# Two-layer hybrid streaming encoder on eight cores: layer 0's tokens rounded before their norm, the bias pieces issued elsewhere, an output tile evacuated by two engines

## The chip, the cores and the metric

The kernel runs as one program on the 8 cores of one Trainium2 chip. Each core does its own share without waiting for the others; cores 0 to 3 are on one die, 4 to 7 on the other. The metric is the device time of the slowest core, in microseconds (us): the median of the runs. In a core, TensorE (PE) multiplies, ScalarE (ACT) rounds and applies functions, VectorE (DVE) and GpSimd (POOL) work elementwise, SyncE (SP) issues the DMAs.

## The reference

One step of an encoder with two layers, for a prompt of 512 tokens (cores 0 to 6, each with its own 192 newest query columns of what it needs) and a sample of 64 new tokens (core 7). Cut to what matters:

```python
for i in range(2):
    h = rmsnorm(x, pre_norm[i])                       # x * rsqrt(mean(x^2) + 1e-6) * gain
    mk, mv = split_cols(rmsnorm(mem, mem_norm[i]) @ w_mem_kv[i], (512, 512))
    if i == 0:   # 12 heads of 128, stick-breaking attention over all keys
        q, k, v, qm, z = split_cols(h @ w_in_a[0], (1536, 1536, 1536, 512, 2048))
        o = sb_prompt(q, k, v)
    else:        # 24 heads of 64 over 3 key heads, window of 128, relative bias, sinks
        q, k, v, qm, z = split_cols(h @ w_in_b[0], (1536, 192, 192, 512, 2048))
        o = swa_core(q, band(k), band(v), bias, key_valid, sink)
    om = mem_attend(qm, mk, mv)                       # 4 heads over 256 memory tokens
    x = x + rmsnorm((concat(o, om) * silu(z)) @ w_out[i], post_norm[i])
```

D_MODEL is 1024, everything is float32. Outputs are x and the new keys and values of every kind.

## The kernel before

A branch on the core's number picks one of two instruction streams, `prompt` (cores 0 to 6) and `sample` (core 7, smaller work). Each engine's stream is written out by hand in the order in which it runs. PE is kept fed by the other four.

**Weights of layer 0.** They come as 94 tiles of 128x1024 float32 (512 KB each, numbered w0 to w93, `RING_TILES`), 8 blocks of 128 columns, one for each k, the eighth of D_MODEL that PE contracts. SP loads them into a ring of six (`load_tile`, L535); tile w waits until PE has done with tile w-6. On the prompt cores each is split into two parts, so that PE can multiply in its fast rounded format without losing accuracy: ScalarE copies the high part (`split_hi`, L1155), then VectorE or GpSimd subtracts to get the low part (`split_lo`: VectorE L1433 for the tiles in `vector_lo`, GpSimd L685 for the rest). Tokens are split alike, and PE multiplies hi with hi, hi with lo and lo with hi. The sample core multiplies float32 as it is.

**Order of layer 0.** Memory keys and values (`mem_project(0)`, w0 to w7: four key tiles, four value tiles), values v of all heads for g = 0 to 3 (w8 to w15, 16 PSUM tiles), gate of the memory part zm (w16 to w19), memory query qm (w20 to w23), key of head 0 (w24), then twelve heads, whose keys, queries and gates take three tiles each, until w63; the output projection out m = 0 to 7 (w64 to w79; the last eight, w72 to w79, feed out 4 to 7), memory keys and values of layer 1 (w80 to w87), norm, first tiles of layer 1. Raw pairs (1 MB each, `load_raw`, L586) are the float32 weights of layer 1, loaded to slots of their own, three of them (`early_raw`) between the head tiles w42, w46 and w50.

**The norm of the tokens before.** ScalarE squares x, VectorE sums the squares (`sum_x`, L1403 to L1406), PE adds over the partitions (`norm_sum`), ScalarE makes the reciprocal root in PSUM, and VectorE scales x by gain and root in four blocks of 128 tokens (`scale_block`, L1417). Only then ScalarE rounds a block (L1211) and VectorE subtracts (`rest_block`, L1425). v's PSUM tiles are copied out as they are (L1493), the key of a head too (L1526); queries and gates are two PSUM halves that are added while scaling (`add_halves`, L1515, L1516).

**Bias pieces.** Layer 1's relative bias is a small table that is spread to 12 pieces in DRAM, each a copy from DRAM to DRAM of 96 KB in rows of 768 bytes (L622), issued by SP right behind w20, w23, ..., w53. They are read back in layer 1.

**Output projection.** An out tile is one PSUM bank with a high and a low half, 192 columns each; the four banks are used in turn. VectorE copies the low-numbered half (L1645) and adds the other (L1646), ScalarE squares the result (L1158), VectorE sums the squares (L1366). Between them both engines split w73 to w84: VectorE does the low parts here, GpSimd none. ScalarE rounds layer 1's memory (L1173) after out 2, VectorE subtracts (`mem_rest`, L1394) after out 4.

**Layer 1** follows `layer1_order`, a list of steps over units of window heads: project x, score s, normalise n, turn t, weigh v; then out1 in two halves.

## Time and profile before

| | |
|---|---|
| runs, median | 480.96 us |
| runs, lowest | 480.49 us |
| the profiled execution | 480.64 us, of it the span of its slowest core, core 1: 479.0 us |
| spans of cores 0 to 7 | 467.3, 479.0, 478.8, 475.6, 475.8, 478.2, 469.0, 461.6 us |
| PE busy on core 1 | 437.8 us (91%) |
| DVE, ACT, POOL busy | 277.8, 182.7, 152.9 us |
| DMA | 86.27 MB, mean 180 GB/s |

A core's span runs from its first to its last instruction; 1.6 us of the execution lie outside. A row of a timeline is: start, duration, engine, source line, operation, output tile <- input tiles, shape, how many instructions of the kind in a row; in square brackets how long the engine had been idle and what released it. `w_in` is a weight tile as it landed, `w_hi` and `w_lo` its parts, `h` the tokens as PE reads them, `mh_hi` and `mh_lo` the memory tokens, `u` the gated attention output.

### The profile page before, as it was taken

What the parts mean: (1) busy time and instruction counts of PE and PEld (TensorE: products, weight loads), DVE (VectorE), ACT (ScalarE), POOL (GpSimd) and SP (SyncE); (2) the same over time, 40 slices, a digit from 0 to 9 for tenths busy, and PEclk for the clock granted to TensorE, in tenths of its full rate; (3) what the DMA queues carried; (4) which work ended last, traced back from release to release, by engine and by line L of the source; (5) the groups of instructions that cost most, each with busy time, mean ns of one, the idle gap of its engine ahead of it and who ended that gap; (6) DMA issues with size and microseconds to landing.
All of it is one profiled execution on the core that took longest, in us unless ns stands there. A gap on an engine that the chain in (4) does not pass through costs nothing.

```text
span 479.0 us, 8611 instructions; the slowest of 8 cores (461.6 to 479.0 us)
## 1 busy us (share of the span) xinstructions
PE 437.8 (91%) x3066; PEld 397.3 (83%) x3066; DVE 277.8 (58%) x513; ACT 182.7 (38%) x291; POOL 152.9 (32%) x68
## 2 busy tenths in 40 slices
...
GB/s 160 302 270 186 103 91 89 89 169 157 261 20 97 47 217 144 111 181 225 180 139 104 132 98 96 123 135 169 321 216 221 336 325 346 284 360 346 324 1 28
DMA packets 28556, 86.27 MB, mean 180 GB/s; under 512 B 5348, under 2 KB 8476, under 8 KB 28380
## 3 DMA queue, kind: packets, MB, share of 16 engines
...
q14 instruction: 21, 0.17, 0.1%
...
## 4 chain that ended last, share of the span: by engine, by line
PE 75%; DVE 10%; DMA 5%; issue 3%; ACT 3%; SPq 1%; POOL 0%; DVEq 0%; ACTq 0%; POOLq 0%
PE ps L704 74%; DMA prompt_w_in<-weights 4%; DVE prompt_w_lo L1433 2%; PE ps L707 1%; DMA prompt_mem_tok<-mem 1%; DVE prompt_mh_lo L1394 1%; ACT prompt_prob L1341 1%; ACT prompt_w_hi L1155 1%; DVE prompt_x_sq L1405 1%; DVE prompt_bias L1714 1%; DVE prompt_yT L1381 1%; DVE prompt_carry L1605 1%; POOL prompt_w_lo L685 0%; DVE prompt_stat L1771 0%; ACT prompt_prob L1224 0%
## 5 line engine op out<-in xcount | busy, mean ns | idle before, releaser
L685 POOL TENSOR_TENSOR prompt_w_lo<-prompt_w_in,prompt_w_hi 128x1024 fp32r<-128x1024 f32 x64 | 152.7, 2410 | 176.3 <-ACT prompt_w_hi L1155 99.0
L704 PE MATMUL ps<-prompt_h,prompt_w_hi 128*128 128x384 f32 (+1 forms) x448 | 137.6, 379 | 6.1 <-POOL prompt_w_lo L685 6.1
L1155 ACT ACTIVATE prompt_w_hi<-prompt_w_in 128x1024 fp32r<-128x1024 f32 x88 | 90.9, 1051 | 69.8 <-DMA prompt_w_in<-weights 69.7
L704 PE MATMUL ps<-prompt_h,prompt_w_lo 128*128 128x192 f32 (+1 forms) x352 | 102.8, 292 | 0.0
L704 PEld LDWEIGHTS ps<-prompt_h,prompt_w_hi 128*128 128x128 f32 x448 | 84.9, 192 | 13.6 <-issue 6.3
L704 PEld LDWEIGHTS ps<-prompt_h,prompt_w_lo 128*128 128x128 f32 x352 | 68.5, 195 | 4.2
L704 PE MATMUL ps<-prompt_w_hi,prompt_h 128*128 128x256 f32 x384 | 70.0, 284 | 1.0 <-DVE prompt_mem_v L1462 1.0
L704 PEld LDWEIGHTS ps<-prompt_w_hi,prompt_h 128*128 128x128 f32 x384 | 60.1, 192 | 1.5 <-issue 1.5
L704 PE MATMUL ps<-prompt_w_lo,prompt_h 128*128 128x256 f32 x192 | 54.3, 283 | 0.0
L704 PEld LDWEIGHTS ps<-prompt_w_lo,prompt_h 128*128 128x128 f32 x192 | 36.8, 192 | 0.0
L704 PE MATMUL ps<-prompt_u,prompt_w_hi 128*128 128x384 f32 x128 | 36.8, 360 | 0.0
L704 PE MATMUL ps<-prompt_w,prompt_h 128*64 128x256 f32 (+4 forms) x320 | 35.7, 358 | 0.0
L1433 DVE TENSOR_TENSOR prompt_w_lo<-prompt_w_in,prompt_w_hi 128x1024 fp32r<-128x1024 f32 x24 | 32.2, 1363 | 4.3 <-ACT prompt_w_hi L1155 3.7
L704 PEld LDWEIGHTS ps<-prompt_w,prompt_h 128*64 128x64 f32 (+1 forms) x320 | 24.2, 142 | 10.1 <-issue 1.8
L704 PE MATMUL ps<-prompt_u,prompt_w_lo 128*128 128x192 f32 x128 | 32.0, 250 | 0.0
L1493 DVE COPY prompt_sb_v<-ps 128x256 f32<-128x256 f32 x24 | 9.9, 420 | 36.7 <-PE ps L704 36.1
L704 PE MATMUL ps<-prompt_mh_hi,prompt_w_hi 128*128 128x256 f32 x64 | 18.1, 313 | 14.3 <-ACT prompt_w_hi L1155 13.7
L1272 ACT ACTIVATE prompt_sb_e<-ps 128x704 f32<-128x704 f32 x12 | 9.1, 759 | 49.6 <-PE ps L704 49.6
L704 PEld LDWEIGHTS ps<-prompt_mh_hi,prompt_w_hi 128*128 128x128 f32 x64 | 13.8, 215 | 14.6 <-issue 14.6
L704 PEld LDWEIGHTS ps<-prompt_u,prompt_w_lo 128*128 128x128 f32 x128 | 24.4, 191 | 0.0
L704 PEld LDWEIGHTS ps<-prompt_u,prompt_w_hi 128*128 128x128 f32 x128 | 24.0, 188 | 0.1
L704 PE MATMUL ps<-prompt_w_hi,prompt_mh_hi 128*128 128x256 f32 x64 | 19.2, 300 | 4.2 <-DVE prompt_w_lo L1433 4.2
...
## 6 DMA issues: line engine op xcount, KB each, us to landing
...
```

The source lines that it names most:

```text
L685: G.tensor_tensor(w_lo[:, s, :, :], w_in[:, s, :, :], w_hi[:, s, :, :].bitcast(F32), ALU.subtract).then_inc(S("w_lo_done"), 1)
L704: return nc.tensor.matmul(out, lhs, rhs, start=start, stop=True, skip_group_check=True)
L707: return nc.tensor.transpose(out, in_, ident[0:rows, 0:rows])
L1155: A(w_hi[:, w % RING, :, :], w_in[:, w % RING, :, :], ACT.Copy).then_inc(S("w_hi_done"), 1)
L1272: A(e[:, :], flat[:, 0:SB], ACT.Exp).then_inc(S("a_done"), 1)
L1341: A(prob1[:, c % 2, t, 0:KEYS], prob1[:, c % 2, t, 0:KEYS], ACT.Exp, bias=stat[:, s, 1, t:t + 1], accum_out=stat[:, s, 2, t:t + 1])
L1381: return V.scalar_tensor_tensor(out=dst[:, k, :], in0=src[:, k, :], scalar=gains[:, g, l, k:k + 1], in1=r, op0=ALU.mult, op1=ALU.mult)
L1394: i = V.scalar_tensor_tensor(out=mh_lo[:, k, :], in0=mt[:, k, :], scalar=gains[:, 2, l, k:k + 1], in1=mh_hi[:, k, :].bitcast(F32), op0=ALU ...
L1405: chain(V.tensor_tensor(x_sq[:, k, :], x_sq[:, k, :], x_sq[:, k + 1, :], ALU.add))
L1433: V.tensor_tensor(w_lo[:, s, :, :], w_in[:, s, :, :], w_hi[:, s, :, :].bitcast(F32), ALU.subtract).then_inc(S("w_lo_done_v"), 1)
L1493: done(V.tensor_copy(vtok[:, t, g * 2 * P:(g + 1) * 2 * P], ps[:, bank(name), 0:2 * P]), name)
L1605: V.tensor_tensor(carry[:, KEYS + CHUNK:2 * KEYS], e[:, 512 + CHUNK:512 + KEYS], e[:, 384:512], ALU.add)
```

## The change

1. **Start.** SP loads w0 first, then the memory, w1 to w3, the constants, w4, w5, and x last, its parts behind w5, w6 and w7. ScalarE rounds x times gain for each k without the norm (`round_x`), VectorE subtracts (`rest_x`). The norm is applied where PSUM is emptied: v by a column `rs_tok` for each token, keys, queries and gates by a row `rs`, so `add_halves` is three instructions in place of two. `scale_block`, `rest_block` and L1211 are gone. PE sums the squares after the first two v tiles (`norm_tokens`). The low parts of w1 to w11 are VectorE's (before: of w1, w3, w5, w7), so GpSimd does w0 and w12 on.
2. **Bias pieces** are issued behind w36, w38, ..., w58, inside the heads. The sample core's past keys and values from head 2 on are issued two tiles earlier.
3. **Output projection.** ScalarE copies the half, VectorE only adds. ScalarE's order for each m is now copy, memory, two high parts, squares; `mem_rest(1, .)` is done at m = 3 and 4, one half each.
4. **One more early raw pair**, behind w74, after the last head's gate.
5. **Layer 1.** A unit's n comes behind the next projection and its turn, and out1's second halves wait for fewer units before their first k.

```diff
-            self.early_raw = [T_HEAD + 14, T_HEAD + 18, T_HEAD + 22] + []
+            self.early_raw = [T_HEAD + 14, T_HEAD + 18, T_HEAD + 22, T_OUT0 + 2 * EARLY_OUT + 2]
-        self.vector_lo = [] if past else [1, 3, 5, 7] + list(range(T_OUT0 + EARLY_OUT, RING_TILES))
+        self.vector_lo = [] if past else list(range(1, T_V + 4)) + list(range(T_OUT0 + EARLY_OUT, RING_TILES))
...
         if i in turns:
             order.append(turns[i])
+        order += [("n", u) for u in scored]
...
             if u == scored[0]:
                 order.append(gates[1])
-            order.append(("n", u))
...
-            t, rest = divmod(w - (T_V + sh.ring + 6), 3)
+            t, rest = divmod(w - (T_HEAD + 8), 2)
             if rest == 0 and 0 <= t < SWT:
...
+        def norm_tokens():
+
+            pe.wait_ge(S("ln_done"), 1)
+            pe.wait_ge(S("bias_sb"), 1)
+            pe.wait_ge(S("sq_summed"), 2)
+            mm(ps[:, NORM_BANK, 0:NK], ones, rs[:, 0:NK], True)
+            for t in range(sh.vblocks):
+                i = mm(ps[:, O_BANK, 2 * P + t:2 * P + t + 1], rs[:, t * P:(t + 1) * P], ones[:, 0:1], t == 0)
+            i.then_inc(S("sum_done"), 1)
...
-                if c or g in (0, 1):
-                    pair_step_done(pe, ("v", i), "free")
+            for u, (g, _) in enumerate(units):
+                if g in ((2,) if c else (0, 1)):
+                    pair_step_done(pe, ("v", u), "free")
...
+        def round_x(q):
+
+            if sh.past:
+                return
+            act.wait_ge(S(f"x_in{q}"), 16)
+            for k in range(q * KT // 4, (q + 1) * KT // 4):
+                A(h[:, k, 0, :], x_tok[:, k, :], ACT.Copy, scale=gains[:, 0, 0, k:k + 1]).then_inc(S("tok_hi"), 1)
...
         for m in range(KT):
-            moved(act, ("out", m))
-            squares(y_sq[:, m, :], yT[:, m, :])
+            if not sh.past:
+                projected(act, ("out", m))
+                A(yT[:, m, :], ps[:, bank(("out", m)), 0:NQ], ACT.Copy).then_inc(S("y_copied"), 1)
             if m == 2:
                 round_mem(1, 0)
                 round_mem(1, 1)
             if m < KT - 2:
                 for w in range(T_OUT0 + RING + 3 + 2 * m, T_OUT0 + RING + 3 + 2 * m + 2):
                     split_hi(w)
+            moved(act, ("out", m))
+            squares(y_sq[:, m, :], yT[:, m, :])
...
-            chain(V.tensor_scalar(dst, ps[:, b, 0:NQ], scale, None, ALU.mult))
-            done(V.scalar_tensor_tensor(out=dst, in0=ps[:, b, NQ:2 * NQ], scalar=scale, in1=dst, op0=ALU.mult, op1=ALU.add), name)
+            if not sh.past:
+                chain(V.tensor_copy(dst, ps[:, b, NQ:2 * NQ]))
+                chain(V.tensor_tensor(ps[:, b, 0:NQ], ps[:, b, 0:NQ], dst, ALU.add))
+            done(V.scalar_tensor_tensor(out=dst, in0=ps[:, b, 0:NQ], scalar=scale, in1=rq, op0=ALU.mult, op1=ALU.mult), name)
...
-            chain(V.tensor_copy(yT[:, m, :], ps[:, b, 0:NQ]))
+            dve.wait_ge(S("y_copied"), m + 1)
             done(V.tensor_tensor(yT[:, m, :], ps[:, b, NQ:2 * NQ], yT[:, m, :], ALU.add), ("out", m))
             if 0 < m < KT - 1:
                 for c in range(2):
                     split_lo(T_OUT0 + 2 * EARLY_OUT + 2 * (m - 1) + c)
```

**The order on the engines.** Three places. VectorE's start before, from the second low part of a weight tile to the first block's rest (`x_sq` and `rstd` are the sums of x's squares, `mem_kT` the memory keys as they are emptied from PSUM):

```order
L1433 TENSOR_TENSOR prompt_w_lo<-prompt_w_in,prompt_w_hi 128x1024
L1456 TENSOR_TENSOR prompt_mem_kT<-ps,prompt_mem_rstd 128x256 x2
L1433 TENSOR_TENSOR prompt_w_lo<-prompt_w_in,prompt_w_hi 128x1024
L1405 TENSOR_TENSOR prompt_x_sq<-prompt_x_sq 128x512
L1406 TENSOR_TENSOR prompt_rstd<-prompt_rstd,prompt_x_sq 128x512
L1456 TENSOR_TENSOR prompt_mem_kT<-ps,prompt_mem_rstd 128x256 x2
L1405 TENSOR_TENSOR prompt_x_sq<-prompt_x_sq 128x512
L1406 TENSOR_TENSOR prompt_rstd<-prompt_rstd,prompt_x_sq 128x512
L1433 TENSOR_TENSOR prompt_w_lo<-prompt_w_in,prompt_w_hi 128x1024
L1417 SCALAR_TENSOR_TENSOR prompt_x_tok<-prompt_x_tok,prompt_gains,ps 128x128 x16
L1425 TENSOR_TENSOR prompt_h<-prompt_x_tok,prompt_h 128x8x128
```

VectorE at the same place of the changed kernel, from the low parts of w2 to w5 to those of w8 and w9 (`prompt_h<-prompt_x_tok` is now `rest_x`, L1460, two k's at a time):

```order
L1468 TENSOR_TENSOR prompt_w_lo<-prompt_w_in,prompt_w_hi 128x1024 x4
L1490 TENSOR_TENSOR prompt_mem_kT<-ps,prompt_mem_rstd 128x256 x4
L1503 COPY prompt_bias_rows<-ps 24x255
L1460 SCALAR_TENSOR_TENSOR prompt_h<-prompt_x_tok,prompt_gains,prompt_h 128x512 x2
L1468 TENSOR_TENSOR prompt_w_lo<-prompt_w_in,prompt_w_hi 128x1024
L1460 SCALAR_TENSOR_TENSOR prompt_h<-prompt_x_tok,prompt_gains,prompt_h 128x512 x2
L1468 TENSOR_TENSOR prompt_w_lo<-prompt_w_in,prompt_w_hi 128x1024
L1496 TENSOR_SCALAR prompt_mem_v<-ps,prompt_mem_rstd 128x256
L1460 SCALAR_TENSOR_TENSOR prompt_h<-prompt_x_tok,prompt_gains,prompt_h 128x512 x2
L1496 TENSOR_SCALAR prompt_mem_v<-ps,prompt_mem_rstd 128x256
L1460 SCALAR_TENSOR_TENSOR prompt_h<-prompt_x_tok,prompt_gains,prompt_h 128x512 x2
L1468 TENSOR_TENSOR prompt_w_lo<-prompt_w_in,prompt_w_hi 128x1024 x2
```

The scaling and the sum of squares no longer stand ahead of the tokens' rest; eight subtractions of 128x512 and four more low parts do. ScalarE in the output projection before, from w71's and w72's high parts on (`y_sq<-yT` are the squares of an out tile):

```order
L1155 ACTIVATE prompt_w_hi<-prompt_w_in 128x1024 x2
L1158 ACTIVATE prompt_y_sq<-prompt_yT 128x192
L1155 ACTIVATE prompt_w_hi<-prompt_w_in 128x1024 x2
L1158 ACTIVATE prompt_y_sq<-prompt_yT 128x192
L1155 ACTIVATE prompt_w_hi<-prompt_w_in 128x1024 x2
```

and in the changed kernel (`yT<-ps` is the copy of a half, on which VectorE's add waits):

```order
L1182 ACTIVATE prompt_w_hi<-prompt_w_in 128x1024 x2
L1327 ACTIVATE prompt_yT<-ps 128x192
L1182 ACTIVATE prompt_w_hi<-prompt_w_in 128x1024 x2
L1185 ACTIVATE prompt_y_sq<-prompt_yT 128x192
L1327 ACTIVATE prompt_yT<-ps 128x192
L1182 ACTIVATE prompt_w_hi<-prompt_w_in 128x1024 x2
L1185 ACTIVATE prompt_y_sq<-prompt_yT 128x192
```

The copy of out 1 now stands behind the high parts of w73 and w74. VectorE there, from the adds of out 0 and out 1 on, in the changed kernel (L1677 is the add, L1468 the low parts, first of w72 and w73):

```order
L1677 TENSOR_TENSOR prompt_yT<-ps,prompt_yT 128x192 x2
L1468 TENSOR_TENSOR prompt_w_lo<-prompt_w_in,prompt_w_hi 128x1024 x2
L1677 TENSOR_TENSOR prompt_yT<-ps,prompt_yT 128x192
L1468 TENSOR_TENSOR prompt_w_lo<-prompt_w_in,prompt_w_hi 128x1024 x2
L1413 TENSOR_TENSOR prompt_rstd<-prompt_y_sq 128x192
```

The low parts stand behind the add of the out tile ahead of them, as before, but the add now waits for ScalarE. SP's stream before has a bias piece between each three weight tiles from w20 on:

```order
L535 DMA prompt_w_in<-weights 128x1024 x5
L622 DMA bias_full<-bias_rows 128x1x192
L535 DMA prompt_w_in<-weights 128x1024 x3
L622 DMA bias_full<-bias_rows 128x1x192
L535 DMA prompt_w_in<-weights 128x1024 x3
L622 DMA bias_full<-bias_rows 128x1x192
L579 DMA out_mk<-prompt_mem_kT 128x1024
```

and the changed one, at the same place and at the output projection:

```order
L536 DMA prompt_w_in<-weights 128x1024 x11
L579 DMA out_mk<-prompt_mem_kT 128x1024
L580 DMA out_mv<-prompt_mem_v 128x1024
L536 DMA prompt_w_in<-weights 128x1024 x10
L625 DMA bias_full<-bias_rows 128x1x192
...
L541 DMA prompt_mem_tok<-mem 128x1024 x2
L536 DMA prompt_w_in<-weights 128x1024 x3
L586 DMA prompt_w_3_100<-weights 128x2x1024
L536 DMA prompt_w_in<-weights 128x1024 x13
```

No bias piece is left among the tiles of zm and qm, and a raw pair of 1 MB stands between w74 and w75.

## Rows read from the trace of the kernel before

**Rows 1.** The waits of PE on core 1: released by, total us, times, longest.
```profile
PE ps L704 <- ACT prompt_w_hi L1155: 13.7, 1, 13.7
...
PE ps L707 <- DVE prompt_z_tok L1734: 1.6, 1, 1.6
...
PE ps L704 <- DVE prompt_u L1795: 1.0, 1, 1.0
```

**Rows 2.** Timeline of ScalarE on core 1, in the start.
```profile
10.59 1.71 ACT L1173 ACTIVATE prompt_mh_hi<-prompt_mem_tok,prompt_gains 128x256 fp32r<-128x256 f32 x4 [1.27 <-DMA prompt_mem_tok<-mem]
...
22.95 1.06 ACT L1155 ACTIVATE prompt_w_hi<-prompt_w_in 128x1024 fp32r<-128x1024 f32 x1 [1.45 <-DMA prompt_w_in<-weights]
```

**Rows 3.** Timeline of VectorE on core 1, in the start.
```profile
29.16 0.76 DVE L1456 TENSOR_TENSOR prompt_mem_kT<-ps,prompt_mem_rstd 128x256 f32<-128x256 f32 x2 [3.60 <-ACT prompt_mem_rstd L1165]
...
31.18 0.69 DVE L1405 TENSOR_TENSOR prompt_x_sq<-prompt_x_sq 128x512 f32<-128x512 f32 x1
...
38.33 3.36 DVE L1433 TENSOR_TENSOR prompt_w_lo<-prompt_w_in,prompt_w_hi 128x1024 fp32r<-128x1024 f32 x1
```

**Rows 4.** Timeline of PE on core 1: norm's sum, third value tile, first v tile.
```profile
38.55 1.10 PE L704 MATMUL ps<-prompt_rstd,prompt_consts 128*128 128x512 f32 x2 [1.00 <-DVE prompt_rstd L1406]
...
41.94 0.55 PE L704 MATMUL ps<-prompt_w_hi,prompt_mh_hi 128*128 128x256 f32 x1 [2.29 <-DVE prompt_w_lo L1433]
...
49.16 0.29 PE L704 MATMUL ps<-prompt_w_hi,prompt_h 128*128 128x256 f32 x1
```

**Rows 5.** Chain that ended last, core 1: 14 v tiles of 24 matmuls each.
```profile
56.04 40.56 PE ps L704 x336
```

**Rows 6.** L1506, first instruction behind v, on cores 0, 1 and 2.
```profile
L1506 DVE CAST prompt_sb_mask_r<-prompt_sb_mask_in x1: 517/517/517, 94.7 to 94.7; 128x704 fp32r<-128x704 f32 x1
...
L1506 DVE CAST prompt_sb_mask_r<-prompt_sb_mask_in x1: 517/517/517, 97.0 to 97.0; 128x704 fp32r<-128x704 f32 x1
...
L1506 DVE CAST prompt_sb_mask_r<-prompt_sb_mask_in x1: 515/515/515, 95.5 to 95.5; 128x704 fp32r<-128x704 f32 x1
```

**Rows 7.** L1526, the keys of the heads emptied, on cores 0, 1 and 2.
```profile
L1526 DVE COPY prompt_sb_kT<-ps x12: 682/683/692, 118.0 to 302.7; 128x512 f32<-128x512 f32 x12
...
L1526 DVE COPY prompt_sb_kT<-ps x12: 681/683/692, 129.6 to 314.3; 128x512 f32<-128x512 f32 x12
...
L1526 DVE COPY prompt_sb_kT<-ps x12: 680/684/691, 126.2 to 310.9; 128x512 f32<-128x512 f32 x12
```

**Rows 8.** Timelines of SP, ScalarE and PE on core 1, at w21.
```profile
97.89 0.46 SPq L535 DMA_DIRECT2D prompt_w_in<-weights  x1
...
110.32 1.06 ACT L1155 ACTIVATE prompt_w_hi<-prompt_w_in 128x1024 fp32r<-128x1024 f32 x1 [7.36 <-DMA prompt_w_in<-weights]
...
114.01 0.66 PE L704 MATMUL ps<-prompt_h,prompt_w_hi 128*128 128x384 f32 x1 [6.08 <-POOL prompt_w_lo L685]
```

**Rows 9.** Stretches of core 1: busy of PE, PEld, DVE, ACT, POOL; clock, DMA share, GB/s.
```profile
106.00:109.00 3.00, 1.94 (x14) 1.71 (x12) 1.20 (x4) 0.00 (x0) 0.00 (x0) 1.00 0.13 43
...
115.00:119.00 4.00, 4.00 (x17) 4.00 (x17) 0.33 (x1) 0.00 (x0) 3.52 (x2) 0.50 0.15 51
...
338.20:348.00 9.80, 9.80 (x71) 9.74 (x70) 7.40 (x13) 6.77 (x11) 0.00 (x0) 1.00 0.86 296
```

**Rows 10.** Timelines of VectorE, ScalarE and PE on core 1, at out 0 to 4.
```profile
339.50 0.36 DVE L1646 TENSOR_TENSOR prompt_yT<-ps,prompt_yT 128x192 f32<-128x192 f32 x1
341.53 2.48 DVE L1433 TENSOR_TENSOR prompt_w_lo<-prompt_w_in,prompt_w_hi 128x1024 fp32r<-128x1024 f32 x2 [1.67 <-ACT prompt_w_hi L1155]
...
343.33 1.06 ACT L1155 ACTIVATE prompt_w_hi<-prompt_w_in 128x1024 fp32r<-128x1024 f32 x1 [0.65 <-DMA prompt_w_in<-weights]
344.30 0.34 ACT L1158 ACTIVATE prompt_y_sq<-prompt_yT 128x192 f32<-128x192 f32 x1
...
345.87 1.06 ACT L1155 ACTIVATE prompt_w_hi<-prompt_w_in 128x1024 fp32r<-128x1024 f32 x1 [0.22 <-DMA prompt_w_in<-weights]
...
342.90 0.41 PE L704 MATMUL ps<-prompt_u,prompt_w_hi 128*128 128x384 f32 x1
```

More of the change, by code:

```diff
@@ L202, in layer1_order @@
     turns = {i + 1: (x + "t", g) for i, (x, g) in enumerate(OWN) if x != "out1"}
-    order = []
+    order, scored = [], []
     for i, x in enumerate(OWN[:-2]):
@@ L360, in emit @@
     rs_mem = take("mem_rstd", [MEM + MT])
+    rs_tok = take("token_rstd", [sh.vblocks])
+    rq = rs[:, K0:NK]
     mk = take("mem_kT", [MH, MEM])
@@ L612, in sync @@
             if w == RING and not sh.past:
+                load_x(1)
+            if w == RING + 1 and not sh.past:
+                load_x(2)
                 load_x(3)
@@ L632, in sync @@
             for hd in range(SBH):
-                if sh.past and w == T_HEAD + 2 + 3 * hd + (7 if hd >= 2 else 0):
+                if sh.past and w == T_HEAD + 2 + 3 * hd + (5 if hd >= 2 else 0):
                     load_past(hd)
@@ L1412, in scale_block @@
[L1412 to L1426 removed]
+                dve.wait_ge(S("tok_hi"), sh.tok_before[l] + k + 1)
@@ new lines, in rest_x @@
+        def rest_x(q):
+            quarter = range(q * KT // 4, (q + 1) * KT // 4)
+            if sh.past:
+                dve.wait_ge(S(f"x_in{q}"), 16)
+                for k in quarter:
+                    V.tensor_scalar(h[:, k, :], x_tok[:, k, :], gains[:, 0, 0, k:k + 1], None, ALU.mult).then_inc(S("tok_lo"), 1)
+            else:
+                for k in quarter:
+                    dve.wait_ge(S("tok_hi"), KT + k + 1)
+                    V.scalar_tensor_tensor(out=h[:, k, 1, :], in0=x_tok[:, k, :], scalar=gains[:, 0, 0, k:k + 1],
+                                           in1=h[:, k, 0, :].bitcast(F32), op0=ALU.mult, op1=ALU.subtract).then_inc(S("tok_lo"), 1)
```

222 lines of the change are left out of this document (107 added, 115 removed).

## The prediction

> **What bounds the kernel now.** I read the page's busy times first (table above): PE 91% busy, nothing else above 58%, so only what PE waits for, and PE's own work, counts. The second view is the list of PE's waits [rows 1]: 13.7 us in one piece at the start, before anything has landed, and two short ones in layer 1 that this change touches (1.6 us for z_tok, 1.0 us for u). The third are timelines where PE waits. In the start VectorE is late: it works in a row from 29 to 58 us, one low part beside GpSimd takes 3.36 us where a pair takes 2.48 elsewhere [rows 3, 10], and PE waits 1.00 and 2.29 us for it, so v begins at 49.16 [rows 4]. Around w21 PE waits 6.08 us: the tile was issued at 97.89, right behind a bias piece, and ScalarE gets it only at 110.32, 12.4 us later [rows 8], while the DMA engines are 13% busy [rows 9]. Afterwards PE runs at a granted clock of 0.50, 1.2 GHz in place of 2.4 [rows 9]. The fourth view compares cores, since each runs free and the slowest counts. From the end of v (L1506) to head 0's key (L1526) core 0 takes 118.0 - 94.7 = 23.3 us, core 1 129.6 - 97.0 = 32.6, core 2 126.2 - 95.5 = 30.7 [rows 6, 7]. The streams are the same; core 0 had no such stall, and it ends at 467.3 against 479.0. In the output projection PE hardly waits, with little to spare: VectorE has w72's low part half way through 341.53 to 344.01, and PE starts out 4 with it at 342.90 [rows 10].
>
> **The start.** w0 goes first and the memory second. The second 512 KB landed at about 10.5 before (ScalarE starts on it at 10.59 [rows 2]), and PE started at 13.7 [rows 1], ScalarE having rounded eight k's and w0 first, VectorE four k's after. Now one rounded k is enough: first matmul near 11.1, 2.6 us earlier. The memory keys' root came at 29.1 [rows 3]; 2.6 earlier is 26.5. From there VectorE is the bound. Its list, as the order shows: 4 keys at 0.38 [rows 3], 1.5; the bias table 0.4; eight `rest_x` of 128x512, a shape not in the trace: two inputs of that size are added in 0.69 [rows 3], I take 0.73, 5.8; four low parts at 1.24 [rows 10], 5.0; two value tiles at 0.4, 0.8. Sum 13.5, so 40.0, and with a microsecond for handing over, v begins at 41.0. Landings do not bind: w5, now eighth, arrives as w3 did, near 22.9 [rows 2], x from then on. v is 16 tiles at 40.56/14 = 2.90 [rows 5], 46.4; `norm_tokens` puts into it what took 1.10 at 38.55 [rows 4] and four small ones, 2.1 together. v ends at 89.5. On core 1 it ended at about 96.6 (56.04 + 40.56): 7.1 gained, so L1506 stands at 89.9 on every core: 4.8 gained on core 0, 7.1 on core 1, 5.6 on core 2. Bounds of `rest_x`: at 0.69 v begins 0.3 earlier; at the 1.24 of a 128x1024 it begins 4 us later.
>
> The additions that stay inside: `add_halves` costs VectorE some 0.46 us more, 32 times, but VectorE is 58% busy and in the heads has idle time between its pieces. If that cover were missing it would be 12 x 0.9 = 11 us; I take 0. v's emptying is the same length.
>
> GpSimd's absence from the start has a rule behind it. In the trace a low part took 3.36 us beside GpSimd and 1.24 without [rows 3, 10]. The Trainium skill, SBUF — State Buffer, section Who interferes with whom, says that a VectorE instruction with two SBUF inputs contends with a GpSimd instruction that reads SBUF; by it the new start runs at undisturbed lengths, and the trace agrees with 3.36 against 1.24. Without this my list would be 4 x 2.1 = 8 us longer.
>
> **The bias pieces.** They leave zm and qm. If they are what held w21, core 1 loses the 32.6 - 23.3 = 9.3 us, core 2 7.4, core 0 nothing. For it: the transfers before it are quick, the DMA is 13% busy in the gap (it is not bandwidth), and a late tile shows right behind a piece. The Trainium skill, DMA: Bandwidth & Descriptors, section Why a DMA increments its semaphore by 16 and not by 1, says that a DMA is split over the largest number up to 16 that divides the slowest dimension of both sides; a piece has an outer dimension of 2, so it would fill two of 16 rings and the next tile's share there waits. The 13% of [rows 9] agrees with it (2 of 16 is 12.5%). In the heads the pieces come one for two tiles. There a tile is issued when PE has done with the one six before, and a head of three tiles takes (314.3 - 129.6)/11 = 16.8 us [rows 7], so six tiles are some 33 us from issue to use. A tile as late as w21 (12.4 us), with the 3.7 us that its two parts took there until PE went on [rows 8], fits in. I take 0 there.
>
> **The output projection.** This costs. VectorE's low part of w72 stands behind the add of out 1, the add behind ScalarE's copy, the copy behind the high parts of w73 and w74 and the squares of out 0 (orders above). w74 lands at 343.3 [rows 10]; high part to 344.39, squares to 344.7, copy to 345.05, add 0.36 to 345.45 and the low part to 346.6. PE wants it at 342.9: 3.7 us. Before, the add of out 1 was done at 339.86 [rows 10]. Then the raw pair: 1 MB at 296 GB/s [rows 9] is 3.5 us of DMA between w74 and w75; with share 0.86 little is free, w75 and w76 come some 3.1 us later, w76 at 348.9 and not 345.8 [rows 10]. Out 5's low part waits for copy 2, behind w76's high part and squares: 350.0, 350.4, 350.7, add 351.2, low part 352.4, where PE is ready at 342.9 + 3.7 + 4.5 = 351.1 (an out tile is 32 matmuls, of which 71 take 9.80 us [rows 9], 4.5): 1.3 us. Out 6: copy 3 stands behind 3.3 us of memory rounds and two high parts, 356.8, low part 358.4; PE ready at 356.9: 1.5. Those behind it lose next to nothing. Sum 6.5 lost. Bounds: 2 (if the tail, where PE waits for VectorE anyway, takes up what VectorE's shorter list saves, eight copies of 0.36), and 10 (3.7 us idle as at w21 lets the clock fall, and 7 us at half speed cost 3.5). The pair itself brings nothing: PE waits for no raw pair before.
>
> **Layer 1.** The order takes z_tok out from behind n, 1.0 of the 1.6 us; another unit's n now stands behind a gate and costs 0.6; out1's second half no longer waits for u, 1.0. Sum -1.1 with small change [rows 1].
>
> **Sum,** spans of the profiled execution: core 0 467.3 - 4.8 + 6.5 - 1.1 = 467.9; core 1 479.0 - 7.1 - 9.3 + 6.5 - 1.1 = 468.0; core 2 478.8 - 5.6 - 7.4 + 6.5 - 1.1 = 471.2. Core 5 (478.2) had the same stall and is near core 2. The slowest is 471.2, 1.6 lie outside: 472.8, and as the profiled execution (480.64) is 0.3 below the median, **473**.
>
> **Rivals.**
> *Output projection hidden* (0.27). ScalarE's and VectorE's new coupling is bounded at 2 us by the tail above: 473 - 4.5 = 468.5. For it: before, PE waited for VectorE behind it too, and a late PE has later tiles ready. Against it: the add's wait is at out 4, ahead of anything that can be saved.
> *Clock or start worse* (0.17). The stall takes the granted clock to 0.50, +3.5 us, or `rest_x` takes 1.24, +4: 477. For it, the 0.50 behind w21's wait [rows 9].
> *The change does not do what it says* (0.07). w21 is late for another cause. Then core 1 keeps its 9.3: 479.0 - 7.1 + 6.5 - 1.1 = 477.3, core 2 478.6, so 480.
> *Slower* (0.04). Pieces inside the heads hold tiles there. A tile that comes 30 us after its issue (33 less its rounding) stops PE; one stall of w21's kind is 9.3 us. From two on the slowest core it is 473 + 18.6 = 491.6, beyond 2%. Speaks for it: a piece now comes every second tile, so trickle may add up on two rings: w21 took 12.4 us to land [rows 8], and a piece now comes each 2 x 5.6 = 11.2 us. Against it: nine of the twelve pieces were among the head tiles before, one for three, and the eleven heads take 184.7 us on cores 0, 1 and 2 alike [rows 7].
>
> **How the numbers follow.** My forecast, 473 with its own range of 471 to 475, has 0.45. The range 466.5 to 478.5 leaves out the slower rival, the one in which nothing helps, and the ends of the others. Two per cent, about what a measurement here can tell, are 471.3 and 490.6. Faster: the hidden stall, 0.27, and a quarter of the forecast's: 0.38. Slower 0.04. Within 0.58.
>
> **What would show it.** First matmul near 11; v begins at 41 and L1506 stands near 90 on all cores; L1526 23.3 us later on cores 1 and 2 too, with no wait for w21; a wait of PE for VectorE's low part of 3 to 4 us at out 4, and about 1 at out 5 and 6; no z_tok wait. Wrong would be: waits of PE for ScalarE's high parts in the heads, v beginning beyond 44, or no wait at out 4.

## The result, and the profile after

| | before | changed |
|---|---|---|
| median, 3 runs each | 480.96 us | 475.79 us |
| lowest | 480.49 us | 474.62 us |
| slowest core's span, profiled | 479.0 us (core 1) | 474.1 us (core 3) |

The ratio is 0.9876, with a 95% interval of 0.9844 to 0.9908: faster by 1.2%, within the 2% that a verdict asks for. A fourth run of each kernel (533.22 and 487.61 us) fell in a slower state of the chip, in which cores of one die show a lower granted clock; it and others like it are left out of all times and ratios here. The forecast was 473 (ratio 0.983), its range 466.5 to 478.5, with "within 2%" the likeliest at 0.58. The total came out within 3 us, just outside the narrow range of 471 to 475. It is made of steps of which one was missed altogether and one was too small, and the slowest core is another than the one I named.

First all cores' spans of the changed kernel:

```profile
core 0: 471.3 us, clock 0.985
core 1: 472.3 us, clock 0.984
core 2: 472.2 us, clock 0.986
core 3: 474.1 us, clock 0.986
core 4: 471.4 us, clock 0.987
core 5: 467.3 us, clock 0.995
core 6: 469.5 us, clock 0.987
core 7: 458.0 us, clock 0.990
```

The spread over the prompt cores is 7 us where it was 12: the stall at w21, which cores 0 and 6 had been spared, is gone. The waits of PE on core 1, to be held against [rows 1]:

```profile
PE ps L707 <- ACT prompt_mh_hi L1207: 12.4, 1, 12.4
PE ps L707 <- DVE prompt_w_lo L1468: 6.8, 4, 4.6
PE ps L707 <- DVE prompt_rstd L1413: 1.8, 1, 1.8
PE ps L710 <- DVE prompt_prob L1585: 1.1, 1, 1.1
PE ps L707 <- DVE prompt_carry_lo L1644: 0.9, 3, 0.3
PE ps L710 <- DVE prompt_y_tok L1831: 0.8, 1, 0.8
```

GpSimd's 6.1 us are gone, and VectorE's low parts have one wait of 4.6 us, which the kernel before did not have. The end of v (now L1538) and the keys (now L1557) on cores 1 and 2, to be held against [rows 6, 7]:

```profile
L1538 DVE CAST prompt_sb_mask_r<-prompt_sb_mask_in x1: 519/519/519, 90.6 to 90.6; 128x704 fp32r<-128x704 f32 x1
...
L1557 DVE TENSOR_TENSOR prompt_sb_kT<-ps,prompt_rstd x12: 678/683/691, 113.8 to 299.4; 128x512 f32<-128x512 f32 x12
...
L1538 DVE CAST prompt_sb_mask_r<-prompt_sb_mask_in x1: 518/518/518, 89.0 to 89.0; 128x704 fp32r<-128x704 f32 x1
...
L1557 DVE TENSOR_TENSOR prompt_sb_kT<-ps,prompt_rstd x12: 681/682/692, 112.3 to 299.3; 128x512 f32<-128x512 f32 x12
```

The first instruction behind v starts at 90.6 and 89.0 (predicted 89.9); from there to head 0's key it is 23.2 and 23.3 us (predicted 23.3, before 32.6 and 30.7). But the eleven heads, which took 184.7 us on every core, take 185.6 and 187.0. The output projection on core 1, ScalarE, VectorE and PE, to be held against [rows 10]:

```profile
328.09 1.06 ACT L1182 ACTIVATE prompt_w_hi<-prompt_w_in 128x1024 fp32r<-128x1024 f32 x1
330.19 1.06 ACT L1182 ACTIVATE prompt_w_hi<-prompt_w_in 128x1024 fp32r<-128x1024 f32 x1 [1.04 <-DMA prompt_w_in<-weights]
331.15 0.35 ACT L1185 ACTIVATE prompt_y_sq<-prompt_yT 128x192 f32<-128x192 f32 x1
331.40 0.31 ACT L1327 ACTIVATE prompt_yT<-ps 128x192 f32<-128x192 f32 x1
...
331.82 0.36 DVE L1677 TENSOR_TENSOR prompt_yT<-ps,prompt_yT 128x192 f32<-128x192 f32 x1 [3.27 <-ACT prompt_yT L1327]
332.09 2.35 DVE L1468 TENSOR_TENSOR prompt_w_lo<-prompt_w_in,prompt_w_hi 128x1024 fp32r<-128x1024 f32 x2
...
333.45 0.66 PE L707 MATMUL ps<-prompt_u,prompt_w_hi 128*128 128x384 f32 x1 [4.61 <-DVE prompt_w_lo L1468]
```

This is the predicted chain in the predicted order: high parts of w73 and w74, squares of out 0, copy of out 1, add, low part, PE. The low part is VectorE's 3.27 us of idleness late. The matmul behind it takes 0.66 us; one of its shape takes 0.36 at the full clock. Stretches of core 1 with the granted clock in the column behind POOL:

```profile
329.00:333.00 4.00, 0.00 (x0) 0.00 (x0) 1.18 (x2) 1.68 (x4) 0.00 (x0) 0.75 0.92 286
333.00:338.00 5.00, 4.55 (x17) 4.58 (x18) 1.44 (x2) 2.07 (x3) 0.00 (x0) 0.52 0.72 272
338.00:342.00 4.00, 4.00 (x28) 3.81 (x28) 2.89 (x4) 4.00 (x12) 0.00 (x0) 1.00 0.59 175
```

So the wait is paid twice over, once idle and again at 1.2 GHz: 17 matmuls begin in the 5 us behind it, and 28 in the 4 us after.

### The profile page after: what moved, and what is told of

The parts are those of the page before. It is cut to its first block, busy times and chain, and to the rows that moved or that the text cites. A ratio compares the mean times of both kernels' runs of the same rounds, so it can differ in the third digit from the quotient of the medians.

```text
span 474.1 us, 8718 instructions; the slowest of 8 cores (458.0 to 474.1 us)
## 1 busy us (share of the span) xinstructions
PE 438.9 (93%) x3074; PEld 396.8 (84%) x3074; DVE 282.8 (60%) x512; ACT 185.9 (39%) x306; POOL 135.3 (29%) x61
## 4 chain that ended last, share of the span: by engine, by line
PE 75%; DVE 9%; DMA 7%; issue 4%; ACT 3%; SPq 0%; DVEq 0%; ACTq 0%
PE ps L707 73%; DMA prompt_w_in<-weights 5%; PE ps L710 2%; DMA prompt_mem_tok<-mem 2%; DVE prompt_w_lo L1468 2%; DVE prompt_sig L1565 1%; ACT prompt_mh_hi L1207 1%; DVE prompt_carry L1642 1%; DVE prompt_sig L1566 1%; DVE prompt_sb_e L1625 1%; DVE prompt_sp_lo L1638 1%; DVE prompt_yT L1428 1%; ACT prompt_prob L1268 0%; DVE prompt_carry_lo L1644 0%; DVE prompt_sp_hi L1637 0%
## 5 line engine op out<-in xcount | busy, mean ns | idle before, releaser
L688 POOL TENSOR_TENSOR prompt_w_lo<-prompt_w_in,prompt_w_hi 128x1024 fp32r<-128x1024 f32 x57 | 135.1, 2397 | 181.4 <-ACT prompt_w_hi L1182 102.5
L707 PE MATMUL ps<-prompt_h,prompt_w_hi 128*128 128x384 f32 (+1 forms) x448 | 134.4, 373 | 0.0
L707 PEld LDWEIGHTS ps<-prompt_h,prompt_w_hi 128*128 128x128 f32 x448 | 83.2, 188 | 7.2
L707 PEld LDWEIGHTS ps<-prompt_h,prompt_w_lo 128*128 128x128 f32 x352 | 66.9, 190 | 4.3
L707 PE MATMUL ps<-prompt_u,prompt_w_hi 128*128 128x384 f32 x128 | 39.9, 380 | 5.2 <-DVE prompt_w_lo L1468 5.2
L1468 DVE TENSOR_TENSOR prompt_w_lo<-prompt_w_in,prompt_w_hi 128x1024 fp32r<-128x1024 f32 x31 | 37.5, 1242 | 0.6 <-ACT prompt_w_hi L1182 0.5
L1524 DVE TENSOR_SCALAR prompt_sb_v<-ps,prompt_token_rstd 128x256 f32<-128x256 f32 x24 | 11.4, 482 | 36.4 <-PE ps L707 33.6
L707 PEld LDWEIGHTS ps<-prompt_u,prompt_w_hi 128*128 128x128 f32 x128 | 25.6, 200 | 5.9 <-issue 5.8
L1565 DVE TENSOR_SCALAR prompt_sig<-prompt_sig 128x192 f32<-128x192 f32 x12 | 22.3, 1859 | 6.5 <-ACT prompt_sig L1319 6.5
L707 PEld LDWEIGHTS ps<-prompt_u,prompt_w_lo 128*128 128x128 f32 x128 | 26.0, 203 | 0.0
L707 PEld LDWEIGHTS ps<-prompt_mh_hi,prompt_w_hi 128*128 128x128 f32 x64 | 13.1, 211 | 13.1 <-issue 12.4
```

The source lines that it names most:

```text
L688: G.tensor_tensor(w_lo[:, s, :, :], w_in[:, s, :, :], w_hi[:, s, :, :].bitcast(F32), ALU.subtract).then_inc(S("w_lo_done"), 1)
L707: return nc.tensor.matmul(out, lhs, rhs, start=start, stop=True, skip_group_check=True)
L1468: V.tensor_tensor(w_lo[:, s, :, :], w_in[:, s, :, :], w_hi[:, s, :, :].bitcast(F32), ALU.subtract).then_inc(S("w_lo_done_v"), 1)
L1524: done(V.tensor_scalar(vtok[:, t, g * 2 * P:(g + 1) * 2 * P], ps[:, bank(name), 0:2 * P], rs_tok[:, t:t + 1], None, ALU.mult), name)
L1565: chain(V.tensor_scalar(sigma, sigma, 1.0, None, ALU.add))
```

## The experiments

Every ratio is to the kernel before, on the same chip. "Best so far" is defined in the sixth. A time such as "z 0 to z 10" runs on PE, from the last matmul of head 0's gate to that of head 10's; "out 3 to out 7" and "out 3 to the last memory key" are read in the same way, the latter being layer 1's last memory key tile.

**1. Only the bias pieces moved.** The kernel before with

```diff
-            t, rest = divmod(w - (T_V + sh.ring + 6), 3)
+            t, rest = divmod(w - (T_HEAD + 8), 2)
```

> The kernel before with one edit: the twelve bias pieces are issued behind w36, w38, ..., w58. Theory (the pieces hold w21): PE's 6.1 us wait for w_lo near w21 and the low clock behind it are gone, L1506 to L1526 is 23.3 us on every core, so core 1 ends near 469.8, core 2 near 471.5, core 5 near 470.5; slowest 471.5, ratio to before 0.985. Inside the heads nothing is lost: L1526 runs over 184.7 us as before. Rival (w21 is late for another reason): cores 1 to 5 keep 30 to 33 us there, ratio 1.00. Rival (pieces in the heads hold tiles): PE waits for high parts between w36 and w58.

Measured 476.9 us, ratio 0.9877 [0.9829, 0.9926]. L1506 and L1526 on core 1:

```profile
L1506 DVE CAST prompt_sb_mask_r<-prompt_sb_mask_in x1: 517/517/517, 94.7 to 94.7; 128x704 fp32r<-128x704 f32 x1
...
L1526 DVE COPY prompt_sb_kT<-ps x12: 678/684/692, 118.0 to 304.0; 128x512 f32<-128x512 f32 x12
```

The stall is gone: 23.3 us. w21 lands 4.3 to 6.4 us after its issue on the seven prompt cores. Before, it was 10.6 to 12.4 us on cores 1 to 5, but only 5.6 and 7.1 on cores 0 and 6, though a piece stood ahead of it there too; why those two were spared no run shows. The move of twelve small DMAs alone gives the whole measured gain, so the rest of the change, which shortens the start by 6 us, nets nothing. The gain is smaller than expected (ratio 0.985): the slowest core is core 2 with 475.3, where v happened to end 1.8 us later than before, and on five cores the granted clock is 0.89 to 0.90 from out 7 to the last memory key. In the heads there is a small price that I had put at nothing: 186.0 us and not 184.7 on core 1; in PE's list there is a wait of 0.5 us for a query's values (L1516) that the kernel before does not have. Cores 3, 4 and 6 kept 184.7 and have no such wait.

**2. The pieces back at their old place,** in the changed kernel.

```diff
-            t, rest = divmod(w - (T_HEAD + 8), 2)
+            t, rest = divmod(w - (T_V + sh.ring + 6), 3)
```

> The changed kernel with the bias pieces back behind w20, w23, ..., w53. Theory: the stall at w21 comes back on cores 1 to 5 with 7 to 9 us, since PE's slack there is that of before; the slowest, core 3, ends near 474.1 + 7.1 = 481, ratio to before 1.00: the pieces are then worth more than the whole of the measured gain. Rival: with the earlier start SP is ahead and the stall is gone anyway, ratio 0.988 as the changed kernel.

Measured 485.22 us, ratio 1.0058 [1.0033, 1.0083]: slower than the kernel before by 0.6%. The wait is back, now on core 0 too, which ends at 483.4:

```profile
PE ps L707 <- POOL prompt_w_lo L688: 8.4, 2, 6.9
```

It is not tied to a core: here w21 lands after 10.5 to 13.3 us on cores 0, 2, 4 and 5, and after 6.0 to 8.3 on cores 1, 3 and 6, of which 1 and 3 had the stall in the kernel before.

**3. All pieces in two DMAs of another shape,** in the kernel before: at w20, one for each half of the partitions.

```diff
-                src = bass.AP(a["bias_rows"].tensor, 2 * t * REL + CHUNK - 1, [[REL, 2], [-1, CHUNK], [1, KEYS]])
-                sp.dma_start(a["bias_full"][:, t, :].rearrange("(h q) k -> h q k", h=2), src).then_inc(S("bias_full"), 16)
...
+                if t == 0:
...
+                    for h in range(2):
+                        src = bass.AP(a["bias_rows"].tensor, h * REL + CHUNK - 1, [[2 * REL, SWT], [-1, CHUNK], [1, KEYS]])
+                        sp.dma_start(a["bias_full"][h * CHUNK:(h + 1) * CHUNK, :, :].rearrange("q t k -> t q k"), src).then_inc(S("bias_full"), 16)
```

> The kernel before, with all bias pieces in two DMAs behind w20 (one for each half of the partitions), whose slowest dimension is 12 in place of 2: the same bytes in the same rows of 768 bytes. Theory (a piece's rows lie on as many of the 16 engines as the slowest dimension allows): 128 rows for each of 12 engines where a piece had 64 for each of two, so w21 is about twice as late, 17 us and not 8.7, once, with the DMA share near 0.75 in the gap and not 0.13; core 1 then ends near 479 + 9 = 488. Rival (rows of 768 bytes go at a fixed rate for the core, whatever engines): twelve times a piece, about 100 us late, above 560.

Measured 494.17 us, a single run; cores 0 to 6 span 479.0 to 492.6 in it. On core 3, the slowest, ScalarE gets w21, issued at 97.19, at 120.31, and PE waits 17.7 us; the DMA share in a stretch of the gap (last column but one) is 0.88:

```profile
110.00:115.00 5.00, 0.00 (x0) 0.00 (x0) 0.00 (x0) 0.00 (x0) 0.00 (x0) 0.50 0.88 197
```

23.1 us from issue to ScalarE, where it was 12.4 behind one piece on core 1 [rows 8]. The 3.7 us that the expectation took off is the time of a tile's two parts and not a landing. A weight tile lands after 4.6 us (median of the page), so the lateness is 18.5 us and was 7.8: 2.4 times for twelve times the bytes. On the other six cores w21 lands after 14.5 to 20.9 us. At a fixed rate for rows of 768 bytes it would have been some 94 us. The Trainium skill, DMA: Bandwidth & Descriptors, section Why a DMA increments its semaphore by 16 and not by 1, lets a DMA use as many engines as the largest number up to 16 that divides the slowest dimension, 2 or 12 here; the shares 0.13 [rows 9] and 0.88 agree with it in kind, though 12 of 16 would be 0.75 (weight tiles are under way beside it). One rival is left: a fixed 7.8 us for each such DMA would give 15.6 for two, which also lies in the range of the cores. Only the DMA share speaks against it.

**4. The old output projection** in the changed kernel, with the raw pair kept: both engines' lists there as before.

```diff
-                A(yT[:, m, :], ps[:, bank(("out", m)), 0:NQ], ACT.Copy).then_inc(S("y_copied"), 1)
...
-            dve.wait_ge(S("y_copied"), m + 1)
+            chain(V.tensor_copy(yT[:, m, :], ps[:, b, 0:NQ]))
...
```

> The changed kernel with the output projection as before: VectorE copies the half and adds, ScalarE's squares stand ahead of the two high parts, both halves of the memory's rest at m = 4. The raw pair behind w74 stays. Theory (VectorE's low part of w72 waits for ScalarE's copy, and the low clock follows the wait): PE's wait of 3 to 5 us at out 4 goes and the clock stays at 2.4 GHz, from out 3 to out 7 18.2 us and up to 1.5 more for the raw pair, where it is 24 to 27; the slowest core ends 5 to 7 us earlier, near 468, ratio 0.975. Rival (the tail waits for VectorE anyway): mk(1,2) is not earlier by more than 1 us, ratio 0.986.

Measured 474.39 us, ratio 0.9844 [0.9795, 0.9893]: no difference to the changed kernel that is clear of noise, and nearer the rival's 0.986 than the expected 0.975. From out 3 to out 7 the clock is at 2.4 GHz throughout on five of the seven cores (0.93 in the mean on cores 3 and 5) and out 4 takes 4.6 to 5.8 us again, but PE still waits for low parts, on core 1 in five places:

```profile
PE ps L707 <- DVE prompt_w_lo L1465: 6.6, 5, 1.6
```

Out 3 to out 7 took 20.7 to 24.3 us, not the 20 I expected: the raw pair costs more where PE is not already late.

**5. Only the raw pair taken out** of the changed kernel.

```diff
-            self.early_raw = [T_HEAD + 14, T_HEAD + 18, T_HEAD + 22, T_OUT0 + 2 * EARLY_OUT + 2]
+            self.early_raw = [T_HEAD + 14, T_HEAD + 18, T_HEAD + 22] + []
```

> The changed kernel without the fourth early raw pair. From out 3 to layer 1's last memory key the changed kernel takes 38.0 to 42.0 us over its cores, the kernel before 31.5 to 35.4, and the version with the old output projection but with the pair 36.0 to 38.2. Theory (two causes that overlap: VectorE's wait for ScalarE's copy at out 4, and the pair's 3.5 us of DMA ahead of w75): out 4's wait of 3 to 5 us stays, the waits at out 5 to 7 go, 2 to 3 us less, 36 to 39. Rival (the pair is the whole loss): 32 to 33. Rival (the copy is the whole loss): 38 to 42 as it was. Layer 1 shows no new wait for a raw pair.

Measured 476.65 us, ratio 0.9872 [0.9838, 0.9906]: no difference to the changed kernel. On core 1 the wait at out 4 stays (4.9 us), and out 3 to the last memory key is 38.5 to 44.9 us over the cores: the rival that the copy is the whole loss holds, as long as the copy is there.

**6. Both.** Old projection and no fourth pair; start, bias pieces and layer 1 of the change. This is "best so far".

> The changed kernel with the output projection as before and without the fourth early raw pair: start, bias pieces and layer 1 of the change, the rest of before. Theory: the two together are the whole loss there, so out 3 to the last memory key takes 32 to 34 us as before, no wait above 1 us at out 4 to 7, the granted clock stays at 2.4 GHz there; the slowest core ends near 467, ratio to before 0.970, which beats both kernels. Rival: part of the loss has moved into the tail, where PE waits for VectorE, 35 us and more, ratio 0.98.

Measured 469.06 us, ratio 0.9723 [0.9704, 0.9742]: 2.8% below the kernel before, and by the ratios 1.5% (some 7 us) below the changed one. Out 3 to the last memory key takes 32.6 to 33.9 us. The stretch of the projection on core 1 of the changed kernel, of 4, 5 and of this one:

```profile
324.00:352.00 28.00, 22.69 (x141) 21.93 (x140) 13.46 (x21) 15.55 (x27) 0.00 (x0) 0.88 0.73 246
```

```profile
324.00:352.00 28.00, 24.26 (x166) 23.45 (x165) 17.24 (x31) 15.41 (x24) 0.00 (x0) 1.00 0.86 284
```

```profile
324.00:352.00 28.00, 22.66 (x143) 22.04 (x142) 14.15 (x23) 16.11 (x28) 0.00 (x0) 0.88 0.65 214
```

```profile
324.00:352.00 28.00, 26.46 (x193) 26.29 (x192) 21.95 (x36) 18.67 (x28) 0.00 (x0) 1.00 0.78 233
```

In the same 28 us PE begins 141, 166, 143 and 193 matmuls (the four stand at nearly the same place: out 3 ends at 326.9 to 328.7). The two causes overlap: taking out the pair is worth 2 matmuls beside the copy and 27 without it. The means over the prompt cores say the same: out 3 to the last memory key takes 40.3, 37.5, 41.3 and 33.3 us, and 32.9 in the kernel before.

**7. The copies of out 0 and out 1 ahead of the high parts,** no fourth pair.

```diff
-            if not sh.past:
-                projected(act, ("out", m))
-                A(yT[:, m, :], ps[:, bank(("out", m)), 0:NQ], ACT.Copy).then_inc(S("y_copied"), 1)
+            for m2 in ((0, 1) if m == 0 else (m,) if m > 1 else ()) if not sh.past else ():
+                projected(act, ("out", m2))
+                A(yT[:, m2, :], ps[:, bank(("out", m2)), 0:NQ], ACT.Copy).then_inc(S("y_copied"), 1)
```

> The changed kernel without the raw pair, and with ScalarE's copies of out 0 and out 1 both ahead of the high parts of w73 and w74; the other copies stay where they are. Theory (what counts is not who copies but what stands ahead of the copy): the wait at out 4 falls from 3 to 5 us to under 1 and the clock stays up; out 5 and 6 wait some 1.5 us each, since copy 2 stands behind w76 and copy 3 behind the memory rounds; out 3 to the last memory key 35 to 36 us, ratio to before 0.976. Rival (the hand-over between the engines is what costs): out 4 waits as before, ratio above 0.98.

Measured 473.48 us, ratio 0.9815 [0.9796, 0.9834]. Out 4 takes 4.5 to 6.2 us where it took 7.9 to 12.6: the wait was not the hand-over but what stood ahead of the copy. The wait moved on to out 5, as expected, but is larger: PE's longest wait on cores 0, 1 and 5 is 2.0 to 2.7 us and not 1.5. On cores 0, 3, 4 and 5 the clock from out 3 to out 7 is 0.93 in the mean, and out 5 takes 8.4 to 9.0 us there, against 6.3 to 6.8 on the other three. The whole misses the expected 0.976. In this order ScalarE is not a place for that copy.

**8. Two instructions for a query or gate, not three.** The middle one, the addition, is left out on the prompt cores.

```diff
             if not sh.past:
                 chain(V.tensor_copy(dst, ps[:, b, NQ:2 * NQ]))
-                chain(V.tensor_tensor(ps[:, b, 0:NQ], ps[:, b, 0:NQ], dst, ALU.add))
```

> The changed kernel without the middle one of the three instructions that empty a query or gate on the prompt cores (the second half is copied but not added, so the products of that half are left out). In the changed kernel z 0 to z 10 takes 139.8 to 141.3 us where it took 139.1, and z 11 to out 0 16.9 where it took 15.8: 3.1 us that I had put at 0. Theory (the three instructions stand in VectorE's chain between a gate and what PE waits for): with two of them, as before, these are 139.1 to 139.5 and 15.9. Rival (GpSimd, the bias pieces or the key's multiplication do it): they stay at 140 to 141.3 and 16.9.

The one time, 474.98 us, decides nothing; on cores 0 to 5 z 0 to z 10 takes 139.0 to 140.1 us and z 11 to out 0 15.8 to 16.4. The third instruction is what the heads lost. How, one group of VectorE's lines shows, between 150 and 300 us on core 2, of the kernel before and of the changed one:

```profile
L1534 DVE TENSOR_SCALAR prompt_sig<-prompt_sig 128x192 f32<-128x192 f32 x9 | 15.0, 1670 | 5.1 <-ACT prompt_sig L1275 5.1
```

```profile
L1565 DVE TENSOR_SCALAR prompt_sig<-prompt_sig 128x192 f32<-128x192 f32 x10 | 24.1, 2415 | 5.9 <-ACT prompt_sig L1319 5.9
```

An addition of 1 to 128x192 numbers takes 2.42 us, as long as GpSimd's low part, 2.40 (the median of L688). Before, it was 1.67. VectorE and GpSimd on core 2 of the changed kernel, at one of these additions:

```profile
177.34 2.46 DVE L1565 TENSOR_SCALAR prompt_sig<-prompt_sig 128x192 f32<-128x192 f32 x1 [0.56 <-ACT prompt_sig L1319]
...
172.60 7.08 POOL L688 TENSOR_TENSOR prompt_w_lo<-prompt_w_in,prompt_w_hi 128x1024 fp32r<-128x1024 f32 x3 [7.31 <-DVE prompt_carry_lo L1644]
```

The addition ends at 179.80, 0.12 us after the low parts at 179.68. On core 2 all eleven additions of the changed kernel's heads 0 to 10 end 0.12 us after a low part, and so do all eleven of the kernel before. What differs is the start: in the changed kernel ten of them begin as a low part begins and wait for the whole of it; before, they began at other places in it and took 0.28 to 2.49 us.

**9. The exponential of the gate in PSUM,** in the best so far: ScalarE writes it to an idle bank, VectorE adds from there.

```diff
-            A(sig[:, :], z_sb[:, :], ACT.Exp, scale=-1.0).then_inc(S("sig_exp"), 1)
+            A(sig[:, :] if sh.past else ps[:, NORM_BANK, 0:NQ], z_sb[:, :], ACT.Exp, scale=-1.0).then_inc(S("sig_exp"), 1)
...
-            chain(V.tensor_scalar(sigma, sigma, 1.0, None, ALU.add))
+            chain(V.tensor_scalar(sigma, sigma if raw is None else raw, 1.0, None, ALU.add))
```

> The best version so far (start, bias pieces and layer 1 of the change, output projection and raw pairs of before; ratio to before 0.9723), with ScalarE's exponential of a head's gate written to an idle PSUM bank, from where VectorE adds 1 to it. In the changed kernel this addition of 128x192 takes 2.42 us in the heads on core 2 (1.67 before, 0.25 at its shortest), as long as one low part on GpSimd. Theory (the third instruction of a gate's emptying moves this addition into GpSimd's low part, and its input and output in SBUF let it be held up): from PSUM it takes 0.4 us or less, z 0 to z 10 falls from 141.2 to 139.1 us and z 11 to out 0 stays at 16.9 or falls to 15.8; the slowest core ends 2 to 3 us earlier, ratio 0.967. Rival (only the instruction's own 0.46 us counts): the addition gets short and the heads stay at 141.

Measured 467.23 us, ratio 0.9697 [0.9664, 0.9729]. The same instruction:

```profile
L1562 DVE TENSOR_SCALAR prompt_sig<-ps 128x192 f32<-128x192 f32 x10 | 3.6, 358 | 5.6 <-ACT ps L1319 5.6
```

0.36 us. z 0 to z 10 is 139.0 us on cores 0 and 2, 139.9 to 141.9 on the others, z 11 to out 0 is 15.8 everywhere. So the old length of the heads, 139.1, is to be had with all three instructions in place. What cores 1, 3, 4 and 5 have above it, 0.8 to 1.3 us, is as much as four cores had in experiment 1, and PE has the same wait for a query's values there (L1544, 0.7 to 0.9 us; 2.2 on core 6); that it is the bias pieces here too was not tried. The expected 0.967 lies in the interval. By the medians the gain over the best so far is 1.8 us, but the two intervals overlap; what is clear of noise is the heads.

**10. ScalarE copies the gate's half,** in the best so far.

```diff
+                projected(act, ("z", hd))
+                A(z_sb[:, :], ps[:, bank(("z", hd)), NQ:2 * NQ], ACT.Copy).then_inc(S("z_copied"), 1)
...
-            add_halves(("z", hd), z_sb[:, :], 1.0)
...
+                zb = ps[:, bank(("z", hd)), 0:NQ]
+                dve.wait_ge(S("z_copied"), hd + 1)
+                chain(V.tensor_tensor(zb, zb, z_sb[:, :], ALU.add))
+                done(V.scalar_tensor_tensor(out=z_sb[:, :], in0=zb, scalar=1.0, in1=rq, op0=ALU.mult, op1=ALU.mult), ("z", hd))
```

> The best version so far with the first of the three instructions of a gate's emptying in the heads done by ScalarE (it copies the half ahead of its exponential, where nothing stands before it but one high part long landed). Theory: VectorE's chain is 0.4 us shorter for each head, but a hand-over of 0.2 us comes in; the addition on the gate keeps 1.6 to 2.4 us; z 0 to z 10 is 139.1 to 140.5 and the ratio 0.970. Rival (a copy on ScalarE costs as in the output projection): 141.2 or more, PE waits for u or carry.

Measured 469.07 us, ratio 0.9731 [0.97, 0.9763]: nothing gained. The heads take 140.4 to 140.6 us, 0.7 less, but the last gate's chain 17.2 to 17.4, 0.4 more.

**11. Both 9 and 10.**

> Both edits of the two runs beside it. Theory: the addition from PSUM alone takes all that the heads had lost, so this is level with it: z 0 to z 10 139.1, z 11 to out 0 15.8 to 16.2 (the last gate's chain is on the path), ratio 0.966 to 0.967. Rival: each takes a part, and only both reach 139.1.

Measured 466.56 us, ratio 0.9684 [0.9647, 0.9721], level with 9 as expected: the intervals lie over each other. It has the lowest median, and the two together are 3.2% below the kernel before.

**12. Layer 1 as before,** in the best so far.

```diff
-        order += [("n", u) for u in scored]
...
+            order.append(("n", u))
...
-                if g in ((2,) if c else (0, 1)):
+                if c or g in (0, 1):
```

> The best version so far with layer 1's order and out1's waits as before. Theory (the new order takes out 1.0 us of the z_tok wait and the 1.0 us wait for u, and costs 0.6 at another unit's probabilities): both waits of before return and the 1.1 us wait for prob goes; the slowest core ends 1.1 us later, ratio 0.975 against 0.972. Rival (the new order only moves waits): no difference.

Measured 472.67 us, ratio 0.9816 [0.9772, 0.9859]. PE's waits in layer 1 on core 0 of this run:

```profile
PE ps L710 <- DVE prompt_z_tok L1762: 2.0, 1, 2.0
PE ps L707 <- DVE prompt_u L1823: 1.0, 1, 1.0
PE ps L710 <- DVE prompt_y_tok L1829: 0.8, 1, 0.8
PE ps L710 <- DVE prompt_prob L1582: 0.4, 1, 0.4
```

and of the best so far:

```profile
PE ps L710 <- DVE prompt_prob L1582: 1.1, 1, 1.1
PE ps L710 <- DVE prompt_y_tok L1829: 0.8, 1, 0.8
PE ps L710 <- DVE prompt_z_tok L1762: 0.5, 1, 0.5
```

4.2 us against 2.4: 1.8 us in waits for layer 1's new order. The medians differ by 3.6. From the last memory key to the end the mean over the prompt cores is 105.8 us here and 102.9 in the best so far, so about 1 us more than the waits account for lies there. Part of it is the clock. The stretch with the z_tok wait on cores 0 and 3 of this run:

```profile
407.11:427.07 19.96, 17.98 (x162) 11.38 (x158) 11.13 (x30) 8.02 (x29) 0.00 (x0) 1.00 1.01 340
...
408.83:430.27 21.44, 19.48 (x161) 12.16 (x158) 11.14 (x30) 8.01 (x29) 0.00 (x0) 0.92 1.00 331
```

The wait is 2.0 us on both. On core 0 the clock stays up; on core 3, the slowest, and on cores 4 and 6 it falls behind the wait, and the same work of PE takes 1.5 us more. In the mean over the cores this is 0.4 us, as one core of the best so far has such a fall too. Most of the rest, 0.6 us, lies behind PE's last matmul, where only the output is finished and written; this takes 8.1 to 9.8 us, by core, in either run.

## Why the prediction was right, and where it was not

**The start** was right to about a microsecond. Predicted first matmul 11, v from 41.0, v's end at 89.9 on every core; measured 12.4, 42.0 and 90.6 on core 1, 87.1 to 90.6 over the prompt cores. The sum assumed one end for all cores. They lie no closer together than before: over cores 0 to 5 the spread is 2.7 us in both kernels.

**The bias pieces** were right: 9.3 us expected on core 1 and 7.4 on core 2, 9.4 (32.6 to 23.2) and 7.4 (30.7 to 23.3) measured; experiments 1 and 2 show it in both directions. By what a piece holds the tile, experiment 3 makes likely and does not show. The step that put their cost in the heads at 0 missed by about 1 us: "fits in" compared w21's lateness with the time of six tiles, but a tile's parts are also made on engines that are not free at any moment.

**`add_halves`** is the step that failed. "VectorE is 58% busy and in the heads has idle time between its pieces ... I take 0." It cost 1.9 to 2.2 us in the heads (0.6 on core 1) and 1.0 to 1.2 at the last gate. The share of idle time was the wrong argument: the gate's values are in the chain that ends at the next head's PE work, and the third instruction moved the addition behind them to where it was held by GpSimd for 0.7 us longer on average. Experiment 8 shows that the instruction is the cause, 9 that it acts through the addition. The bound that I named, 11 us, was far above it; the value between was not derived.

**The output projection** was right in mechanism and too small: 6.5 us predicted. On core 1 out 3 to out 7 took 26.5 us after 18.3, 8.2 more; on core 3, 8.6. The term that was mis-sized is the wait at out 4: 4.6 us and not 3.7 on core 1 (w74 landed later), and then the low clock, 0.52 over 5 us, which cost some 2.2 us and which I had set aside as part of a rival at 0.17. Over the prompt cores the wait was 3.1 to 5.0 us and the clock fell on all but core 5. [rows 9] had shown that clock behind the wait at w21; it belonged in the forecast. The terms for the raw pair, 1.3 and 1.5 at out 5 and 6, came at 0.3 and 0.9 on core 1: PE was already so late that the pair was mostly behind that (experiments 5 and 6).

**Layer 1** was right in sign: -1.1 predicted. The waits for z_tok (1.6), u (1.0) and y_sq (0.6) are gone from PE's list, prob is 1.1 and not 0.4, y_tok is new with 0.8: -1.7. The y_tok wait is not the new order's, as experiment 12 has it too. The clock is a term that I had left out: in the kernel before it fell behind the z_tok wait on core 2 (0.92 in that stretch), and in the changed kernel on no core.

**The sum.** Core 1: 468.0 predicted, 472.3 measured; of the missing 4.3, 0.6 are in the start, 1.6 in the heads, 1.7 from out 3 to out 7, and 0.4 behind it. Core 2: 471.2 and 472.2. That core 2 fits to 1 us is luck: 3.0 us missed in the heads and 2.0 between out 7 and the last memory key were made up by 3.2 more than predicted behind that, with 1.5 of it the clock of the paragraph above, and by 1.0 in the start. The slowest is core 3, for which I had worked out no sum. Of the rivals, "clock or start worse" has half come true, its clock and not its start, and its 477 is nearer to the measured 475.8 than my 473. "Hidden" fell by experiment 6: there was nothing hidden, some 7 us lay there. Of "slower" a trace is left, the 1 us of experiment 1.
